# The second layer's modulation product moved into the first layer's attention, with bf16 one-hots and a reordered second routing, head and read-back

## What was changed

The front end multiplies only the first layer's modulation. The second layer's 24 steps become twelve jobs of two steps each, at twelve of the attention's 26 steps, with the weights in three places that are free by then; VectorE adds each job's partial product to the row buffer, and the columns follow after the fourth job. The one-hot matrices become bf16: the token number is split in a high and a low part, and the gates in three bf16 parts, which are added after the product. In the second routing the second shared-expert product is taken ahead of the counts, half of the shared output ahead of the one-hot products, and the gate one-hot product behind the first tile's transposes. In the head, two transposes of the latent stream go behind the first query product. At the end of an expert loop GpSimd's register arithmetic stands ahead of the last scatter, and the read-back is released before the waits for the gathers.

```diff
+ADA_JOBS = (4, 6, 8, 10, 12, 14, 15, 17, 18, 20, 21, 23)
+COLUMNS_AT = 13
...
+            if l == 0 and i in ADA_JOBS:
+                jobs.add(("ada", ADA_JOBS.index(i)), "vector")
...
-        ONE_S = HN[:, 0:2, :].rearrange("p s (j c) -> p s j c", j=TOP_K)
+        ONE_S = [HN[:, s_, :].bitcast(BF16)[:, 0:TOP_K * P].rearrange("p (j c) -> p j c", j=TOP_K) for s_ in (0, 1)]
...
+        def ada_home(at):
+            if at < ADA_FRONT:
+                return ADAW[:, at % ADA_RING]
+            if at % 3 == 2:
+                return QKV[:, :, 0:HALF]
+            m = (CP_[:, 4 * C_CH:12 * C_CH], item(("mixc", 0))[:, 0:8 * SEQ])[at % 3]
+            return m.rearrange("p (j c) -> p j c", j=4)
...
+                elif at >= ADA_FRONT + 3:
+                    sp.wait_ge(bank_filled, jobs.filled(("ada", (at - ADA_FRONT - 3) // 2)))
...
+                if l == 0:
+                    sp.wait_ge(bank_filled, jobs.filled(("yh", 0, 1)))
+                    for n in range(ADA_GROUPS, DEPTH * ADA_GROUPS):
+                        for k in range(KD):
+                            ada_load(n, k)
+                    sp.wait_ge(bank_filled, jobs.filled(("ada", len(ADA_JOBS) - 1)))
+                    load(RW, a["router_w"][l].rearrange("(p k) e -> p k e", k=KD), router_in)
...
+            def ada_job(m):
+                l, G, first = 1, m // 4, m % 4 == 0
+                b = start(("ada", m))
+                if first:
+                    for j in range(4):
+                        row = 12 * l + 4 * G + j
+                        pe.matmul(b[32 * j:32 * j + 32, :], ident[:, row:row + 1].to_broadcast([P, 32]), ADAB,
+                                  start=True, stop=False)
+                for k in (2 * (m % 4), 2 * (m % 4) + 1):
+                    at = ADA_FRONT + 2 * m + k % 2
+                    pe.wait_ge(*ada_arrived(at))
+                    for j in range(4):
+                        mm = pe.matmul(b[32 * j:32 * j + 32, :], CSP[k // 4][:, k % 4, :], ada_home(at)[:, j, :],
+                                       start=not first and k % 2 == 0, stop=k % 2 == 1)
+                mm.then_inc(bank_filled, 1)
...
+                    if l == 0 and t == 0:
+                        stream_T(l, 1, 2)
+                        stream_T(l, 1, 3)
...
-                    if l == 0 and f == 3:
-                        columns(1)
-                    if l == 0:
-                        ada_steps(ADA_C[f])
...
-                        pe.wait_ge(ada_read, DEPTH * ADA_GROUPS)
+                        pe.wait_ge(ada_read, ADA_GROUPS)
+                    if l == 0 and i in ADA_JOBS:
+                        ada_job(ADA_JOBS.index(i))
+                    if l == 0 and i == COLUMNS_AT:
+                        columns(1)
                     if 0 <= i - PV_LAG < n:
                         product(i - PV_LAG)
...
-                if l < DEPTH - 1:
-                    shared_in(full[1])
+                shared_in(full[1])
...
+                if l == DEPTH - 1:
+                    for g in range(len(full)):
+                        act_transposed(g)
+                    for name in jobs.order[-ROTATING:]:
+                        read_out(name)
+                    shared_out(0)
...
-                        mm = pe.matmul(O_BANK[0][:, 0:BLOCKS[l]], ONE_S[:, g % 2, j, :], ONE_C[l][g % 2][:, j, :],
+                        mm = pe.matmul(O_BANK[0][:, 0:2 * BLOCKS[l]].rearrange("p (w c) -> p w c", w=2), ONE_S[g % 2][:, j, :],
+                                       ONE_X[l][g % 2][:, j, :, :],
                                        start=g + j == 0, stop=g == len(full) - 1 and j == TOP_K - 1)
...
+                    shared_out(1).then_inc(shared_added, 1)
...
                 tokens_T(At(0, 0), first=True)
+                if summed:
+                    for g in range(len(full)):
+                        pe.wait_ge(onehot_g, g + 1)
+                        for j in range(TOP_K):
+                            mm = pe.matmul(O_BANK[1][:, 0:3 * BLOCKS[l]].rearrange("p (w c) -> p w c", w=3), ONE_S[g][:, j, :],
+                                           ONE_G[g][:, j, :, :], start=g + j == 0, stop=g == len(full) - 1 and j == TOP_K - 1)
+                    mm.then_inc(onehot_used, 1)
...
+                        if m % 4 == 0:
+                            drained(("ada", m), ts(MROW[:, slot, :], b[:, :], const("plus")[:, G:G + 1], None, ALU.add))
+                        else:
+                            drained(("ada", m), tt(MROW[:, slot, :], MROW[:, slot, :], b[:, :], ALU.add))
...
+                if l == 0:
+                    send(4)
+                    send(5)
...
+                pool.wait_ge(list_ready, 2 * l + 2)
+                more = pool.value_load(LIST[0:1, LISTED:LISTED + 1], min_val=0, max_val=EXTRA)
+                out_n = [pool.snap((more + (every + UNROLL - 1 - w)) // UNROLL * 16) for w in range(UNROLL)]
+                in_n = [pool.snap((more + (every + AHEAD + UNROLL - 1 - w)) // UNROLL * 16) for w in range(UNROLL)]
+                turned = pool.snap(more + (every + 1))
                 if scatters:
                     copied += 1
                     scatter(At(0, every - 1), column_of(l, every - 1), copied)
...
                         pool.wait_ge(L[f"y_out{w}"], out_n[w])
+                pool.nop().then_inc(y_sent, 1)
+                for w in range(UNROLL):
                     pool.wait_ge(L[f"x_in{w}"], in_n[w])
                 pool.wait_ge(L["xT_scalar"], turned)
                 pool.wait_ge(L["xT_vector"], turned)
-                pool.nop().then_inc(y_sent, 1)
+                pool.sem_inc(moves, 1)
```

More of the change, by code:

```diff
@@ L239 @@
 ADA_RING = 4
-ADA_Q, ADA_KV, ADA_C, ADA_BQK = (2, 2, 2, 2), (3, 3, 3, 3), (2, 2, 2, 2, 3, 3), (3, 3, 0, 0)
+ADA_Q, ADA_KV = (2, 2, 2, 2), (2, 2, 2, 2)
+ADA_JOBS = (4, 6, 8, 10, 12, 14, 15, 17, 18, 20, 21, 23)
+ADA_FRONT = ADA_GROUPS * KD
+COLUMNS_AT = 13
 T_LAG, PV_LAG = 1, 2
@@ L275, in plan @@
         for v in (0, 1):
-            for kk in range(4):
+            for kk in range(2 if v > l else 4):
                 jobs.add(("hT", l, 1, v, kk), "scalar" if l and v == 0 else ("scalar", "vector")[kk % 2])
@@ L282, in plan @@
             jobs.add(("q", l, t), "scalar")
+            if l == 0 and t == 0:
+                for kk in (2, 3):
+                    jobs.add(("hT", l, 1, 1, kk), ("scalar", "vector")[kk % 2])
             if l == 0:
@@ L305, in plan @@
                     jobs.add(("S", l, u), "scalar")
+            if l == 0 and i in ADA_JOBS:
+                jobs.add(("ada", ADA_JOBS.index(i)), "vector")
+            if l == 0 and i == COLUMNS_AT:
+                jobs.add(("columns", 1), "scalar")
             if i == 0:
@@ L325, in plan @@
             jobs.add(("hT", l, 2, full[-1], h), "scalar")
-        if l < DEPTH - 1:
-            jobs.add(("sh", l, full[1]), "scalar")
+        jobs.add(("sh", l, full[1]), "vector" if l else "scalar")
         jobs.add(("count", l), "vector")
@@ L342, in plan @@
         if l == DEPTH - 1:
-            jobs.add(("sh", l, full[-1]), "vector")
             for t in full:
@@ L464, in hybrid_backbone @@
         ONCE_SB = QA_[:, D:D + ONCE_W]
-        CSP = PT.rearrange("p s c -> p (s c)")[:, 640:640 + KD * 32].rearrange("p (k v) -> p k v", k=KD)
+        CSP = [m[:, :].rearrange("p (k v) -> p k v", k=KD // 2) for m in (SIL, ACTT)]
+        WOT = KF[:, 0].rearrange("p m s c -> p (m s c)").rearrange("p (s c) -> p s c", s=2)
         ADAB = RW.rearrange("p k e -> p (k e)")
@@ L798, in ada @@
                 at, l, G = n * KD + k, n // ADA_GROUPS, n % ADA_GROUPS
-                pe.wait_ge(ada_in[at % ADA_RING], 16 * (at // ADA_RING + 1))
                 if k == 0 and n >= 2:
                     pe.wait_ge(ada_read, n - 1)
-                if k == 0 and n in (1, 5):
-                    pe.wait_ge(modc_ready, 1 + n // 5)
+                if k == 0 and n == 1:
+                    pe.wait_ge(modc_ready, 1)
                 b = O_BANK[n % 2]
[L805 to L808, removed]
+                if k == 0:
                     pe.wait_ge(ada_bias, 16)
@@ L855, in columns @@
                 pe.wait_ge(ada_read, ADA_GROUPS * l + 1)
-                for h in (0, 1):
-                    for k in range(KD):
-                        mm = pe.matmul(O_BANK[1][64 * h:64 * h + 64, 4 * k:4 * k + 4], MROW[:, l, k:HALF:KD],
+                b = start(("columns", 1)) if l else O_BANK[1]
+                for k in range(KD):
+                    for h in (0, 1):
+                        mm = pe.matmul(b[64 * h:64 * h + 64, 4 * k:4 * k + 4], MROW[:, l, k:HALF:KD],
                                        const("pick")[:, 4 * h:4 * h + 4], start=True, stop=True)
-                mm.then_inc(modc_picked, 1)
+                mm.then_inc(bank_filled if l else modc_picked, 1)
             def stream_T(l, v, kk):
@@ L924, in _ @@
                     for kk in range(4):
-                        if l == 0 and v == 1 and kk == 2:
```

(132 more changed lines are left out.)

77 lines of the change are left out of this document (40 added, 37 removed).

## The program it belongs to

```python
def ada_modulation(cvec, w, b):                 # w: 1024 x 6144, one per layer
    m = jax.nn.silu(cvec) @ w + b
    return jnp.split(m, 6, axis=-1)
...
    for l in range(DEPTH):
        sh1, sc1, g1, sh2, sc2, g2 = ada_modulation(c, ada_w[l], ada_b[l])
        csh1, csc1, cg1, csh2, csc2, cg2 = ada_modulation(c_ctx, ada_w[l], ada_b[l])
        hx = modulate(x, sh1, sc1)
        px = hx @ w_in[l]                       # queries, keys, values, Hyena channels
        ...                                     # attention, neighbourhood attention, long convolution
        x = layer_norm(DN_ALPHA * x + g1 * (ox @ w_out[l]), ln1_g[l], ln1_b[l])
        hx2 = modulate(x, sh2, sc2)
        x = layer_norm(DN_ALPHA * x + g2 * moe_per_sample(hx2, *moe_args), ln2_g[l], ln2_b[l])
```

## Baseline

| | us |
|---|---|
| median of 3 runs (1444.75 to 1446.6) | 1446.31 |
| profiled execution, its own time | 1448.18 |
| its span in the trace | 1446.2 |
| TensorE matmul busy (90%) | 1297.5 |
| VectorE busy (37%) | 533.3 |
| GpSimd busy (21%) | 300.0 |
| ScalarE busy (20%) | 289.6 |

### Its profile

The page is one execution under the profiler, slowest core; times in us unless marked ns, Lnnn a source line. Parts: engine busy times, 40 slices in busy tenths (PEclk is TensorE's granted clock), DMA queues, the critical chain, the costliest instruction groups (busy, mean ns, idle before and its releaser), DMA issues.

```text
span 1446.2 us, 19145 instructions
## 1 busy us (share of the span) xinstructions
PE 1297.5 (90%) x6420; PEld 716.9 (50%) x6421; DVE 533.3 (37%) x1302; ACT 289.6 (20%) x711; POOL 300.0 (21%) x393
## 2 busy tenths in 40 slices
PE   4999999888879999989988969899985999999993
PEld 1443445444445566656655634466543554545451
DVE  5302514355574322213322205636456411111124
ACT  0100011443210122212222221112521011111110
POOL 1000001553204133333323210100720401010000
PEclk9899999989998999999999989999997999999997
DMA  9869683400225899999999559341422999999960
GB/s 338 314 259 358 258 318 124 118 1 1 102 102 209 321 375 381 360 367 376 378 384 387 199 208 400 117 158 63 117 103 73 381 392 386 405 407 400 406 247 30
DMA packets 110011, 373.32 MB, mean 258 GB/s; under 512 B 17978, under 2 KB 24380, under 8 KB 100696
## 3 DMA queue, kind: packets, MB, share of 16 engines
q1 hardware_dynamic: 86040, 313.51, 57.4%
q0 software_dynamic: 23008, 55.40, 10.4%
q10 hardware_dynamic: 864, 3.15, 0.5%
HBM read 368.78 MB, written 30.47 MB: 276 GB/s over the span
## 4 chain that ended last, share of the span: by engine, by line
PE 43%; SPq 13%; DVE 4%; DMA 4%; issue 3%; ACT 1%; POOL 0%; POOLq 0%; DVEq 0%; ACTq 0%
PE bank L1275 11%; SPq L619 11%; PE bank L1307 6%; PE bank L1297 6%; PE bank L888 3%; PE bank L1263 3%; PE bank L1089 2%; PE bank L896 2%; DMA weights<-in_exp_w 2%; PE bank L978 1%; PE bank L964 1%; SPq L740 1%; SPq L731 1%; DMA a_q<-scratch_y 1%; DMA qkv<-in_exp_w 1%
## 5 line engine op out<-in xcount | busy, mean ns | idle before, releaser
L1275 PE MATMUL bank<-weights,b_qk 128*64 128x256 f32 (+2 forms) x1040 | 160.5, 385 | 2.8 <-DVE b_qk L2182 2.5
L1275 PEld LDWEIGHTS bank<-weights,b_qk 128*64 128x64 f32 (+2 forms) x1040 | 111.1, 147 | 62.5 <-issue 34.9
L2188 DVE TENSOR_TENSOR expert_act<-silu_a,bank 128x128 f32<-128x128 f32 x76 | 21.8, 287 | 313.2 <-ACT silu_a L1571 313.2
L1307 PE MATMUL bank<-tokens_h,a_k 128*128 128x512 f32 x208 | 103.4, 621 | 0.0
L2409 POOL DMA_INDIRECT shift_scale_gate_norm<-scratch_h,gather_index x82 | 84.7, 1033 | 70.9 <-POOL gather_index L2406 42.8
L1297 PE MATMUL bank<-weights,expert_act_T 128*64 128x512 f32 (+2 forms) x260 | 92.0, 620 | 7.9 <-DMA weights<-in_exp_w 4.4
L1275 PE MATMUL bank<-features_h,b_qk 128*32 128x256 f32 (+2 forms) x512 | 95.2, 381 | 0.5
L1089 PE MATMUL bank<-weights,features_h 128*128 128x512 f32 x192 | 84.3, 593 | 0.8 <-ACT features_h L1378 0.8
L1571 ACT ACTIVATE silu_a<-bank 128x128 f32<-128x128 f32 x76 | 21.1, 277 | 314.4 <-PE bank L1275 314.4
L1263 PE MATMUL bank<-tab,shift_scale_gate_norm 128*128 128x128 f32 x624 | 82.1, 275 | 0.0
L2182 DVE COPY b_qk<-bank 128x512 f32<-128x512 f32 x78 | 54.0, 692 | 70.3 <-PE bank L1263 70.3
(11 more groups left out here) (335 smaller groups left out, 1967.0 us busy)
## 6 DMA issues: line engine op xcount, KB each, us to landing
weights<-in_exp_w SPq DMA_DIRECT2D x195, 512.0 KB, 11.3
shift_scale_gate_norm<-in_ada_w SPq DMA_DIRECT2D x48, 1024.0 KB, 7.8
features_h<-in_exp_w SPq DMA_DIRECT2D x64, 512.0 KB
qkv<-in_exp_w SPq DMA_DIRECT2D x64, 512.0 KB
a_q<-in_exp_w SPq DMA_DIRECT2D x32, 512.0 KB
weights<-in_w_in SPq DMA_DIRECT2D x6, 2048.0 KB
shift_scale_gate_norm<-scratch_mod POOLq DMA_DIRECT2D x16, 512.0 KB, 8.8
probs_T<-in_exp_w SPq DMA_DIRECT2D x16, 512.0 KB
```

The lines of the kernel that those rows point to most:

```text
L1275: mm = pe.matmul(ab[r, 0:2 * HIDDEN].rearrange("p (m h) -> p m h", m=2), XGT[:, u.slot() % 2, k, r], expert_w13(slot)[:, :, k, :], start=k ...
L1307: mm = pe.matmul(ACC[g][h][:, :], GROW[:, u.slot() % 2, g * P:(g + 1) * P], YSB[:, u.slot() % 2, h * HALF:(h + 1) * HALF], start=False, st ...
```

## Expected

TensorE was taken to bound the kernel where the modulation acts; gains of 14 us net in front end and attention, 4 us read-back, 2 us second routing and 2 us head sum to 22 us: 1446 becomes 1424 us, range 1410 to 1438.

## Timing with the edit

| | before | after |
|---|---|---|
| median of 10 runs, us (lowest to highest) | 1448.67 (1444.75 to 1455.09) | 1443.17 (1440.83 to 1448.11) |
| profiled execution, its own time | 1448.18 | 1440.99 |
| its span in the trace | 1446.2 | 1438.9 |

The account below looks back on a forecast made before the run.

Parts of the forecast that it names:

- Front end: Before the first attention: half the modulation's products and bias products, 28.7 us, leaves the front end, all of it on the path.
- the reordered head: In the head: its new order of work was counted as a gain of 2 us.
- the weights would keep up: In the front end: weight transfers keep pace with TensorE once 24 MB fewer are asked for.
- Attention: First layer's attention: 28.7 us comes back in twelve steps, 14 us filled from idle time; net 14 us gained.
- The prediction's counter-case: Attention: jobs hold up the softmax chain, weights landing late, 3 us per job, about 1452 us; chance of slower 0.07.
- The filling: First layer's attention: it idles about 20 us waiting for the softmax chain, of which the jobs fill 14 us.
- Read-back: Between last scatter and read-back: about 6 us, mostly register arithmetic that now runs earlier; 4 us should go.
- Second routing: Bf16 one-hots and reordered second routing bring the first expert product some 6 us forward; only 2 us counted.

## Afterwards

### Why the forecast was wrong

**The main cause.** Of 22 us forecast, 5.5 us came, and what is missing was lost in the first layer's attention. The first jobs (a job is two of the 24 moved weight steps) ask for their weights just when the attention's own 4 MB, the output projection's weights, are on the way, and TensorE stands still for 13.9 us at the first job, with a halved clock behind it. With nothing changed but the steps at which the jobs stand, their first at step 9 instead of 4 (and the column picks one step later), the kernel took 1424.85 us instead of 1443.17, and the attention 176.4 us instead of 193.4. The ratio to before is 0.9833 (0.9791 to 0.9874) instead of 0.9951 (0.9933 to 0.9968). Putting three of the jobs' transfers ahead of the projection's moved the wait to the second job (14.7 us) and left the time at 1444.35 us. With the products and their evictions kept and 21 of the 24 transfers left out, the attention took 176.2 us; with the 24 steps left out altogether, 172.1 us. So the products cost 4.1 us, and the late transfers cost the other 17.2 us of the 193.4.

**Front end: the mechanism held, the term was a little small.** It was forecast that 28.7 us of modulation products leave a front end in which TensorE is the full engine, and 2 us more for the reordered head. The attention starts 33.0 us earlier. The difference is at least in part the second layer's column picks, which left the front end too and were not counted (2.1 us in the attention after). No run takes the head's part by itself. That the weights would keep up once 24 MB fewer are asked for held only in part: TensorE still waits 6.3 us for the modulation's weights, where it waited 7.1 us.

**Attention: the step that failed.** Twelve jobs were to bring 28.7 us of products and fill 14 us of idle time, a growth of 14.7 us; a wait for their weights stood at nothing in that sum, because the attention was taken for a stretch with the DMA engines at rest. It grew by 29.6 us. That rest was read from windows at 280 to 360 us. From 252 us on, in the kernel before, six transfers of the output projection were under way (the issue, then a window of 5 us, with the DMA share and GB/s last):

```profile
252.17 4.40 SPq L619 DMA_DIRECT2D weights<-in_w_out  x6
...
255.00:260.00 5.00, 4.49 (x36) 2.58 (x36) 2.12 (x9) 4.12 (x17) 4.28 (x6) 1.00 1.03 228
```

They are 4 MB that the DMA engines carried from about 254 to 269 us, and the jobs were to begin inside that time. The prediction's counter-case, jobs that hold up the softmax chain while their weights land late, did name the late weights, but as 3 us at every job; it was 13.9 us at one. (Twelve times 3 us on top of 1424 us would also make 1460 us, not the 1452 us that it gave.)

The filling was sized about right. The waits for the softmax chain fell by 12.7 us, from 22.7 to 10.0, and with the stall gone the attention grew by 12.6 us, from 163.8 to 176.4 us, near the forecast 14.7. That nearness is partly luck, for the steps cost less than was sized and the rest cost more. Without the 24 steps the attention already took 172.1 us, 8.3 us more than before: the bias products (4.0 us) and the column picks (2.1 us) stand in it, and the granted clock is 0.91 where it had been 0.96. The steps themselves, with 21 of their transfers left out, then added only 4.1 us.

**How the order of the queue makes the wait.** All these transfers are issued by one engine. The job's megabyte was issued at 223.2 us behind the 4 MB and landed at 241.8; issued ahead of them, at 216.8, it was in use by 227.2. The Trainium skill's page "DMA: Bandwidth & Descriptors", section "Queues, rings and completion order", says that each DMA engine takes the descriptors of such a queue in ring order. The traces agree: with the order swapped, it was the fourth transfer, the next behind the 4 MB, that came late (issued 229.2, landed 248.7).

**The clock.** From 235 to 250 us the granted clock is 0.51, the lower of TensorE's two levels, 1.2 GHz, after TensorE had done nothing since 227.9 us; the same products took 1.93 us there and 1.04 us later. With the jobs moved, the attention's mean granted clock is 0.99 instead of 0.93, and TensorE's busy time in it 162.4 us instead of 167.5, 5.1 us less for the same products. The Trainium skill's page "TensorE: Matmul & The Clock Gate", section "Part 1: The HAM clock gate", tells of the same two levels, the lower one after idleness; the trace agrees with 0.51.

**Read-back: mis-sized and misread.** Between the last scatter and the read-back that waits for it, 4 us of register arithmetic were to go. The start of the read-back came 1.5 us closer to the start of the scatter (5.3 us instead of 6.9). Most of the stretch was not arithmetic: the chain of work that ended last shows GpSimd's empty loop over possible extra blocks, from 843.3 to 848.1 us before, and it stands there still (835.6 to 839.8 us after). The first product of the read-back sums starts 1.5 us earlier relative to the last scatter (10.5 instead of 12.0 us), and the last one no earlier (69.2 instead of 68.6 us behind the scatter), so at its end none of the 4 us is left.

**Second routing: mis-sized, and given back.** The first expert product was to come 6 us earlier, with 2 us kept. From the last routing product it came 1.6 us earlier (40.9 instead of 42.5 us): the products that were moved ahead leave TensorE waiting for the first gathered tokens, which set the start now, as the timeline after shows:

```profile
1135.72 1.95 PE L1319 MATMUL bank<-tab,shift_scale_gate_norm 128*128 128x128 f32 x8 [8.47 <-DMA shift_scale_gate_norm<-scratch_h,gather_index]
```

The loop behind it, with the DMA engines at 0.96 over that stretch (0.95 before), then takes 265.2 us from its first to its last product of this kind where it took 263.7. So 0.1 of the 1.6 us is left at the loop's end; the tail behind it is 0.9 us shorter, for a reason that no run shows.

**What stays open.** The first layer's expert loop, whose code is unchanged but for GpSimd's register arithmetic just ahead of the last scatter, took 361.0 us before and 357.8 us after. It took 357.8 us too with three transfers put first, but 360.5 us with the jobs moved, with 21 transfers left out, and without the jobs. These 3 us are a good part of the measured gain of the change, no step of the forecast named them, and no run here tells their cause: as far as the gain rests on them, it is luck.

### What to carry to other kernels

Before work is moved into a stretch with idle engines, read that stretch's transfers as well, over its whole length and above all at its start: an average over its middle hides the burst that opens it. Work that brings its own weights needs a place in the transfer queue as well as one in the program; if a large transfer is due at the same time, start the work after that has landed rather than swapping the order, which here handed the wait to the next job. Two waits of one size at two places may have one cause: take it away (here by leaving out transfers and, apart from that, by moving the jobs) before concluding that the engine is the limit.

### What was not expected of the hardware

The output projection's 4 MB move at two rates, though their rows have one length. The kernel before, from 252 to 271 us, the rate in 40 equal slices:

```profile
GB/s 0 0 0 129 103 336 280 224 173 250 216 216 211 190 185 259 362 384 375 379 371 246 207 203 198 194 241 207 207 203 207 207 276 229 319 371 349 233 86 60
```

Each half of the projection comes as two transfers of 512 KB, onto 64 partitions each, and then one of 1 MB onto 128 partitions, all in packets of about 2 KB (4.17 MB in 2132 packets). The DMA engines show a share of 1.02 to 1.06 throughout, but carry 228 GB/s from 254.5 to 259.5 us and 211 GB/s from 262.5 to 267.5 us, against 361 GB/s from 259.75 to 262.25 us and 335 GB/s from 268 to 269.5 us. By order and bytes the slow stretches are the transfers onto 64 partitions; no run changed their shape, so that the width is the cause is not shown. The 4 MB took some 15 us; at 361 GB/s throughout they would take under 12 us, by estimate.

Filling idle time also paid by the clock. With the jobs' products, and 21 of their 24 transfers left out, the attention ran at a granted clock of 0.96, without the products at 0.91. TensorE's busy time rose by only 14.3 us (165.7 instead of 151.4) for 24 steps that show some 26 us by themselves, and its idle time fell by 10.2 us, which is how they cost only 4.1 us.
